# The exponent of a decay matrix, summed on TensorE instead of VectorE

**Trace summary.** One profiled execution on the slowest core, in us unless ns is written; L12 is line 12 of the kernel. 1 busy time (PEld: TensorE's weight loads), 2 busy tenths in 40 slices (PEclk: granted clock), 3 DMA queues, 4 the chain that ended last, 5 costly groups with the idle time before them and its releaser, 6 DMA issues.

```text
span 507.3 us, 6730 instructions; the slowest of 8 cores (496.7 to 507.3 us)
## 1 busy us (share of the span) xinstructions
PE 330.8 (65%) x2667; PEld 170.9 (34%) x2667; DVE 274.0 (54%) x651; ACT 96.2 (19%) x178; POOL 211.7 (42%) x185
## 2 busy tenths in 40 slices
PE   2999999978489586996898840005650295008685
PEld 1445467744344286993643410001100010001121
DVE  2420796838889346638313996888926702580000
ACT  2211113433832222345201220100100000000000
POOL 0000000634293457401000387777566867575720
PEclk9999999989869789999799865555885577559979
DMA  7954030684712293044088399999999999999992
GB/s 188 327 161 167 0 118 8 233 276 181 238 28 93 41 338 164 4 148 168 1 315 319 102 304 325 323 313 316 323 303 328 335 319 329 327 324 321 323 363 69
DMA packets 34736, 112.44 MB, mean 222 GB/s; under 512 B 12816, under 2 KB 12816, under 8 KB 32144
## 3 DMA queue, kind: packets, MB, share of 16 engines
q0 software_dynamic: 18432, 67.12, 40.6%
q1 hardware_dynamic: 11968, 44.36, 25.6%
q10 hardware_dynamic: 4304, 0.52, 0.7%
HBM read 111.20 MB, written 0.79 MB: 221 GB/s over the span
## 4 chain that ended last, share of the span: by engine, by line
PE 40%; DMA 28%; DVE 13%; issue 11%; POOL 4%; ACT 1%; SPq 1%; POOLq 0%; DVEq 0%; ACTq 0%
DMA ring<-in_v_tab,rows_u 19%; PE ps L641 6%; PE ps L411 6%; PE ps L422 5%; DMA ring<-in_u_tab,rows_u 4%; POOL ring L1551 4%; PE ps L837 4%; PE ps L439 3%; DVE tblk L1244 2%; DMA wring<-in_w_gb 2%; PE ps L465 1%; PE ps L783 1%; PE ps L769 1%; PE ps L482 1%; DVE ring L1443 1%
## 5 line engine op out<-in xcount | busy, mean ns | idle before, releaser
L837 PE MATMUL ps<-ring,lw 128*64 128x512 f32 x256 | 80.2, 733 | 124.6 <-DMA ring<-in_v_tab,rows_u 124.3
L1443 DVE SCALAR_TENSOR_TENSOR ring<-ring,h 128x1024 f32<-128x1024 f32 x64 | 77.9, 1227 | 55.6 <-DMA ring<-in_u_tab,rows_u 54.2
L1551 POOL DMA_INDIRECT ring<-in_u_tab,rows_u x64 | 72.3, 1130 | 38.8 <-issue 18.9
L1551 POOL DMA_INDIRECT ring<-in_v_tab,rows_u x64 | 69.3, 1082 | 36.6 <-issue 14.3
L837 PEld LDWEIGHTS ps<-ring,lw 128*64 128x64 f32 x256 | 16.3, 155 | 187.9 <-issue 114.5
L411 PE MATMUL ps<-xg,wring 128*128 128x512 f32 x64 | 30.7, 644 | 9.4 <-DVE xg L1058 9.4
L1480 POOL TENSOR_TENSOR rn<-ms,half_neg 128x8 f32<-128x8 f32 x5 | 8.2, 1656 | 56.1 <-DVE ms L1129 49.1
L422 PE MATMUL ps<-xg,wring 128*128 128x512 f32 x64 | 28.1, 595 | 0.0
L1475 DVE TENSOR_TENSOR yo<-x,ps 128x512 f32<-128x512 f32 x1 | 0.7, 689 | 46.8 <-PE ps L837 46.8
L1043 ACT ACTIVATE gel<-dots 128x16 f32<-128x16 f32 x4 | 0.9, 216 | 112.6 <-DVE ring L1443 112.6
L411 PEld LDWEIGHTS ps<-xg,wring 128*128 128x128 f32 x64 | 13.2, 208 | 26.0 <-issue 16.7
(11 more groups left out here) (334 smaller groups left out, 664.8 us busy)
## 6 DMA issues: line engine op xcount, KB each, us to landing
wring<-in_w_pq SPq DMA_DIRECT2D x3, 2048.0 KB, 9.8
wring<-in_w_ga SPq DMA_DIRECT2D x2, 2048.0 KB, 12.5
wring<-in_w_gb SPq DMA_DIRECT2D x2, 2048.0 KB, 10.7
wring<-in_w_y SPq DMA_DIRECT2D x2, 2048.0 KB, 13.7
xT<-in_x SPq DMA_DIRECT2D x8, 256.0 KB, 8.0
wring<-in_w_k SPq DMA_DIRECT2D x8, 256.0 KB, 9.4
wring<-in_w_v SPq DMA_DIRECT2D x1, 2048.0 KB, 18.0
wring<-in_w_q SPq DMA_DIRECT2D x1, 2048.0 KB, 9.5
```

Source lines behind the costliest of these rows:

```text
L837: last = pe.matmul(ps[n * OWN:(n + 1) * OWN, 2, :], lw[:, v // PK % 2, v % PK, :], ring[:, g % RING, n * 512:(n + 1) * 512], start=v == 0, ...
L1443: stt(r, r, 1.0, h2[:, :], ALU.mult, ALU.mult, accum_out=dots[:, n:n + 1]).then_inc(s["dot_done"], 1)
L1551: G.indirect_dma_start(out=ring[:, g % RING, :], out_offset=None, in_=table, in_offset=bass.IndirectOffsetOnAxis(ap=rows_u[:, n:n + 1], ax ...
```

**Old kernel.**

| | before |
|---|---|
| time, median of 3 runs | 509.74 us |
| the profiled execution's own time | 509.15 us |
| its span | 507.3 us |
| spans of the eight cores | 496.7 to 507.3 us |
| TensorE, products | 330.8 us busy, 65% |
| VectorE | 274.0 us busy, 54% |
| GpSimd | 211.7 us busy, 42% |
| ScalarE | 96.2 us busy, 19% |
| 105 to 116 us: granted clock | 0.84 |
| 116 to 126 us: granted clock | 1.00 |
| 126 to 140 us: granted clock | 0.81 |

**Computes.**

```python
gc = jnp.cumsum(g, axis=-1)
causal = idx[:, None] >= idx[None, :]
decay = jnp.exp(jnp.where(causal, gc[..., :, None] - gc[..., None, :], -jnp.inf))
kb = k * beta[..., None]
lower = jnp.where(strict, jnp.einsum("bhncd,bhnsd->bhncs", kb, k) * decay, 0.0)
...
attn = jnp.einsum("bhncd,bhnsd->bhncs", q, k) * decay
```

**Modification.** The exponent is now summed wholly in bank 3, in one accumulation of three products: `ident` times `neg64` gives the mask, `causal` times `gtmp[5]` (which holds minus `gdec`, repeated along 64 columns) gives minus the sum of the row's token, and `same64` times `gm` is as before. ScalarE reads the bank and writes `decay`. VectorE's two operations are gone, and so is the semaphore between. The buffer `gtmp[3]` takes over another use of `gtmp[5]`.

```diff
             def decay_rows(t):
 
+                if t:
+                    pe.wait_ge(s["gexp_ready"], t)
+                rows3 = ps[:, 3, :].rearrange("p (a b) -> p a b", a=H)
+                pe.matmul(rows3, ident, bc(M["neg64"], H, 1), start=True, stop=False)
+                pe.matmul(rows3, M["causal"], bc(gtmp[5][:, t, :], CH, 2), start=False, stop=False)
                 pe.wait_ge(s["gmask_ready"], t + 1)
-                if t:
-                    pe.wait_ge(s["gexp_in"], t)
-                pe.matmul(ps[:, 3, :], M["same64"], gm[:, :, :].rearrange("p a b -> p (a b)"), start=True, stop=True)\
-                  .then_inc(s["grow_mm"], 1)
+                pe.matmul(rows3, M["same64"], gm[:, :, :], start=False, stop=True).then_inc(s["grow_mm"], 1)
...
-            pe.wait_ge(s["gexp_in"], TT)
+            pe.wait_ge(s["gexp_ready"], TT)
...
-            A(ekd[:, :, :], gtmp[5][:, :, :], ACT.Exp).then_inc(s["gsum_exp"], 1)
+            A(ekd[:, :, :], gtmp[3][:, :, :], ACT.Exp).then_inc(s["gsum_exp"], 1)
...
             def decay_exp(t):
-                act.wait_ge(s["gexp_in"], t + 1)
-                A(decay[:, t % 2, :, :], decay[:, t % 2, :, :], ACT.Exp).then_inc(s["gexp_ready"], 1)
+                act.wait_ge(s["grow_mm"], t + 1)
+                if t >= 2:
+                    act.wait_ge(s["upper_ready"], t - 1)
+                A(decay[:, t % 2, :, :], ps[:, 3, :].rearrange("p (a b) -> p a b", a=H), ACT.Exp).then_inc(s["gexp_ready"], 1)
...
-            def decays(t):
-
-                dve.wait_ge(s["grow_mm"], t + 1)
-                if t >= 2:
-                    dve.wait_ge(s["upper_ready"], t - 1)
-                link(tt(decay[:, t % 2, :, :], ps[:, 3, :].rearrange("p (a b) -> p a b", a=H), bc(gsum[:, 0, t * H:(t + 1) * H], CH, 2), ALU.subtract))
-                tt(decay[:, t % 2, :, :], decay[:, t % 2, :, :], bc(M["neg64"], H, 1), ALU.add).then_inc(s["gexp_in"], 1)
-
...
-            tt(fl(gtmp[5][:, :, :]), gsum[:, 1, :], gsum[:, 0, :], ALU.subtract).then_inc(s["ekd_in"], 1)
-            decays(0)
+            tt(fl(gtmp[3][:, :, :]), gsum[:, 1, :], gsum[:, 0, :], ALU.subtract).then_inc(s["ekd_in"], 1)
             for t in range(TT):
-                if t < LT:
-                    decays(t + 1)
                 uppers(t)
```

More of the change, by code:

```diff
@@ L294, in build @@
             beta_ready softplus_in softplus_exp decay_ready gsum_mm gsum_exp ekd_in
-            lsq_ready lms_ready lrs_ready latent_ready lT_mm lT_taken ang_ready trig_ready dve_step act_step             gsq_ready gms_ready grn_ready gnormed gderived kd_ready vbeta_ready gT_mm gT_taken gmask_ready grow_mm gexp_in gexp_ready
+            lsq_ready lms_ready lrs_ready latent_ready lT_mm lT_taken ang_ready trig_ready dve_step act_step             gsq_ready gms_ready grn_ready gnormed gderived kd_ready vbeta_ready gT_mm gT_taken gmask_ready grow_mm gexp_ready
             gkk_mm upper_ready lrow_ready gqk_mm gqk_taken lblk_stored lblk_loaded xblk_ready xrow_loaded spare_loaded
```

**Predicted.** The prediction took the gapless chain of waits through TensorE, VectorE and ScalarE as the bound: 1.4 (gates) + 1.75 (third tile) + 1.85 (fourth) = 5.0 us, less 1.4 back from VectorE, 3.6 us later: 513.2 us, range 510.6 to 515.6.

**Outcome.** The kernel now needs 0.78% more time.

The change makes the kernel slower by 0.78%: the ratio of its time to the time before is 1.0078, with a 95% interval of 1.0052 to 1.0105. On the 509.74 us of before that is 513.7 us. The plain medians, 515.95 and 510.56 us of 13 runs each, lie further apart, because some runs of each, in which the cores of one die had a lower clock, are in them and not in the ratio.

A forecast was written before the change was run, and what follows sets the result against it.

The forecast's parts named there:

- Two more products cost 1.75 us of TensorE a tile: TensorE, all four tiles: a pass over 512 columns takes 0.44 us, a float32 product two passes; 7 us in all.
- The gates come 1.4 us later: First two tiles: 3.5 us come on, but the gate product waited for weights from 114.68 to 116.12; 1.4 us later.
- The third tile adds 1.75 us: Third tile's row sums follow the gates directly on the chain of waits, so its two products add 1.75 us.
- The fourth tile adds 1.85 us: Fourth tile's row sums must wait for the third's exponential behind a 1.28 us table load; TensorE idled there anyway; 1.85 us.
- 1.4 us come back where VectorE's work for the fourth tile stood: VectorE's fourth-tile work stood ahead of its use of the third tile's products; its removal gives back about 1.4 us.
- the sum, 3.6 us: Whole change: 5.0 us added by gates, third and fourth tiles, less 1.4 us back from VectorE, 3.6 us later.
- The rival: Products run while TensorE waits; VectorE's 1.4 to 1.55 us come off for two tiles; about 507 us; chance 0.06 (faster by over 0.5%).
- the ring: 105 to 143 us into the span: TensorE, VectorE and ScalarE hand four tiles round; the chain of waits runs through it.

**Why the forecast held in total and missed in three steps.**

The forecast was 3.5 us slower, 513.2 us with a range of 510.6 to 515.6; measured is a factor of 1.0078 (1.0052 to 1.0105), 4.0 us or 513.7 us. The interval lies wholly in the class that the forecast gave a chance of 0.62, slower by over 0.5%. The main cause is the two extra products a tile on TensorE, at the places where TensorE holds the chain: put alone into the kernel of before, with their result thrown away and VectorE's operations kept, they made the same factor, 1.0079 (1.0046 to 1.0112). The new wait of the row sums for ScalarE's exponential, alone, made 1.0014 (0.9971 to 1.0057). Part of the loss is TensorE's clock: before, TensorE's waits for VectorE hid the passes of the first tile that ran at the low clock, and the new products fill these waits. All pieces below are medians of the eight cores in one profiled execution each, unless single cores are named.

- **Two more products cost 1.75 us of TensorE a tile.** Right: the third tile, behind the gate product, took 9.92 us before, 11.64 with the extra products and 13.36 with them issued twice. The profile records each product as two passes of 0.43 us. The Trainium skill, FP8 and Floating Point Precision, TensorE Precision Notes, says that true float32 takes four passes through the array; as an estimate from that page, two products of 512 columns at 2.4 GHz are 1.71 us, and the trace agrees.
- **The gates come 1.4 us later, since 3.5 us of products meet the slack of their weights and small waits.** The size came out, 10.2 to 11.7 us after the z product, but only in part for this reason: the step missed in its cause, and its size is luck. The slack belonged to the one core that I read; there the chain of waits stood on the weights' transfer for 11.22 us, and not on the first two tiles. That core waited 1.45 us for weights, two others 0.5 and 0.6 us, and five not at all; four started their gates at 9.8 to 9.9 us, one at 11.3 because its clock had fallen. The median of 1.5 us stands between two cases. With the clock up, the first tile's key products end 0.5 us later (10.4 us after the z product against 9.9); with the clock down in the first tile's sums 2.2 us later (12.1 us, on four cores). Of the 3.4 us of new products, at the full clock, about 1.8 fell into TensorE's waits for VectorE, since with VectorE's operations kept these key products end at 11.6 us, and VectorE's relief gave another 1.1.
- **The third tile adds 1.75 us.** Right: 1.72.
- **The fourth tile adds 1.85 us, for passes and the wait behind the table load.** This step failed. (The fourth tile's row sums stand between the key products of the second tile and those of the third.) The passes are free there: with the products alone VectorE's use of the third tile's key products came 7.53 us after the end of the second tile's, against 7.5 to 8.3 before. So is the wait of 1.55 us: with both it came after 7.55 us. What costs is TensorE's clock. In the change the granted clock went from 1.00 to 0.50, that is from 2.4 to 1.2 GHz, after that wait, and the piece took 9.0 to 9.3 us on the eight cores, 1.4 to 1.7 us longer. The forecast had no term for it. Nor is the fall sure to come: with the same wait of 1.55 us and the new products issued twice the clock fell there on two cores of eight. The Trainium skill, TensorE: Matmul & The Clock Gate, What's actually happening, says that the gate has only these two levels; a stretch of 2 us in the profile shows 0.75 or 0.90 where the level changes within it, and the trace agrees. Of the table load, the Trainium skill, ScalarE: Activation LUTs, What ACT_TABLE_LOAD costs, gives about 1283 ns and 1380 ns of drain, 2.66 us in all. The load took 1.28 us here; the exponential started at 130.67, 0.01 us after it, and the load 0.10 us after the SiLU, so this trace shows no drain beside it, and the measurement decides.
- **1.4 us come back where VectorE's work for the fourth tile stood.** Wrong in place. The 1.6 us between the key products of the third tile and their use did go, to 0.05, but they went just as well with VectorE's operations kept, once products and wait made TensorE later. VectorE's relief counts at the second tile, where its two operations used to stand between the first sums and the free bank: 1.1 us against the products alone, 1.7 us against products and wait.

The last two steps together were to add 0.45 us (1.85 less 1.4) to a piece that grew by 1.4. That is the 1 us by which the sum, 3.6 us, lies below what the pieces show: +1.5 to the gates, +1.7 at the third tile and +1.4 at the fourth, 4.6 us, and the stretch as a whole shows 4.5. The time, 4.0 us with an interval of 2.7 to 5.4, is too coarse to show it. An estimate from single cores says how much of it is the clock: with the clock up at both places the change would need 10.44 + 11.64 + 7.55 = 29.6 us up to VectorE's use of the third tile's key products, where before needs 28.0 in the median, so 1.6 us of the 4.5 where the weights are there in time; most of the rest is the clock. Why nothing of the loss is regained later was argued from the order of the work, and the trace bears it out: from the block solve to the end it is 358.0 us before and 357.6 after.

The rival, that the products fall into time in which TensorE waits anyway while VectorE paces the ring, holds for the fourth tile and for half of the first two tiles' products (1.8 of 3.4 us), but not for the third tile. When TensorE's row sums did not need to wait but the queries' transposes did (the exponential of the third tile taken early), the kernel stood at 1.0028 (0.9989 to 1.0067), with the fourth tile at 7.04 us where the clock stayed up and 8.73 where it fell.

**What to carry to other kernels.**

Work moved from an idle-looking engine to a busy one is judged tile by tile: the same two products cost 1.7 us where TensorE held the chain and nothing where it waited for VectorE, and the same two VectorE operations gave over 1 us at one tile and nothing at another. Waits that a change fills had been hiding something: the passes at the low clock in the first tile cost nothing before, and 1.7 us once the waits were gone. Read the slack on several cores, since a wait for weights that hides work on one core may not exist on the others. When an operation leaves one engine, look where its semaphore goes: here it went behind a table load, and though the idle time that followed was hidden, the clock that fell after it was not.

**What the runs showed of the hardware.**

- The length of the idle time just before does not say by itself whether TensorE's clock falls. After 1.55 us it fell to 0.50 within the six passes on all cores in the change, and after 1.54 us it stayed at 1.00 on all cores in the kernel with VectorE's operations kept; with the new products issued twice it fell on two cores of eight after the same 1.55 us, and with the wait alone both were seen, the two passes taking from 1.10 to 2.05 us on different cores. What sets it stays open.
- A fallen clock can make steps in the time of a piece, not a spread. The gates started 12.15 or 13.85 us after the z product in one kernel, 11.5 or 13.2 in another, and the fourth tile took 7.04 or 8.73 us in a third: 1.7 us apart each time. (With the wait alone the first tile's key products were 0.9 to 1.3 us late, by different amounts.) A difference of that size in one place needs all eight cores before it is put down to an edit.
- A float32 product of 512 columns repeated along the innermost axis ran as fast as one of distinct columns: 1.02 us for its two passes in L503 and in L505 (starts 0.86 us apart).
